# Three changes to the norms of a two-block network: residual stages make the statistics, two norms share one input pass, cross-attention's keys are multiplied first

## The chip, the cores and the metric

The kernel runs on one core of one Trainium2 chip. The metric is the device time of one execution in microseconds (us), smaller being better. TensorE does the matrix products, ScalarE, VectorE and GpSimd do the elementwise work, SyncE issues the loads. In the profile they are PE (its weight loads PEld), ACT, DVE, POOL and SP.

## What is computed

The reference is a network of two blocks over 512 tokens with 1024 features, in float32. Cut to what bears on this change, it is:

```python
def rms_norm(x, gain):
    return x * lax.rsqrt(jnp.mean(x * x, axis=-1, keepdims=True) + RMS_EPS) * gain

# first block
for layer in range(2):
    xn = rms_norm(x, mix_norm[layer])
    x = x + mixer(xn) @ w_out                # two kinds of attention, then an mLSTM
    x = x + cross_attention(rms_norm(x, xattn_norm[layer]), rms_norm(mem, mem_norm[layer]))
    x = x + conv_ffn(rms_norm(x, ffn_norm[layer]))
x = rms_norm(x, final_norm)
# second block
h = rms_norm(x, g_mix) * (1 + scale) + shift
proj = h @ w_in                              # then two recurrences, and a merge into y
x = x + gate * (merged @ w_out)
h2 = rms_norm(x, g_ffn) * (1 + scale2) + shift2
x = x + gate2 * mixture_of_experts(h2)
```

Between the end of the first block and the start of the second one norm follows directly on another: `final_norm` and then `g_mix`.

## The kernel before

All activations lie in SBUF with the features on the 128 partitions: `g.x` is eight tiles (`KT`) of 128 x 512, tile k holding features 128k to 128k+127 of all 512 tokens. The program is a row of stages written out by hand. Each stage is one block of its own: every engine runs its own list of instructions, waits for the others through semaphores, and all engines meet at the end of the block before the next stage starts on any of them.

A product in float32 accuracy is made of three fast ones (lines 220 to 222). Each operand is cut into a rounded part `hi` (a copy on ACT) and a rest `lo` (the whole less the rounded part, subtracted on POOL or DVE). So before a product can start, its weights need one ACT copy (1.9 us for 128 x 2048) and one POOL subtraction, and each tile of the input needs an ACT copy and a subtraction.

A norm (`class Norm`) is a chain over four engines. ACT squares the eight tiles of x into two buffers (L264). PE sums each over the partitions with a matrix of 1/1024 (L293, four small products a tile, into 32 rows each of bank 7); the square of tile k waits until the sum of tile k-2 is made. ACT takes the root (L270), DVE the reciprocal (L309), PE spreads the result over all partitions (L302), and DVE multiplies each tile of x by its gain and by the spread bank (L313, L321). Where products follow, ACT rounds each tile (L277), and the rests of the even tiles are made on DVE (L317) and of the odd tiles on POOL (L328).

The stages in question:

- `stage_dense_residual` (seven times) accumulates an output product in all eight banks, and in its last step DVE adds bank m to tile m of x as soon as it is complete (L553, L555).
- `stage_cross_attention` (twice). Before its first head, PE's list is: sums of the norm, keys of head 0 (48 products with the memory input), the spread, values of head 0, queries of head 0. ACT's list is: round the KEY weights, round the memory tiles, squares, root, round the VALUE weights, round the QUERY weights, round the eight tiles of the input. POOL subtracts for KEY and VALUE, then for the odd tiles. DVE subtracts the memory tiles, then the QUERY weights, then takes the reciprocal.
- `stage_ffn_up` (twice), `stage_mlstm` and `stage_router` start with the same norm. In `stage_ffn_up` POOL's list is: weights of slot 0, weights of slot 1, odd tiles; ACT's list is: round slot 0, squares, root, round slot 1, round the tiles. The router's stage also issues the loads of the first four experts' weights when it starts.
- `stage_norm` is a stage of its own that applies `final_norm` to x in place. `stage_recurrent_in` follows it: a second norm with shift, then a rounding and a rest for each tile, then 20 products of 24 pieces in four banks.

## Time and profile before

| | |
|---|---|
| median of 3 runs | 2862.37 us (2857.76 to 2865.11) |
| the profiled execution's own time | 2864.57 us |
| its span in the profile | 2862.7 us |
| PE busy | 2532.1 us, 88% of the span |
| DVE busy | 1187.8 us, 41% |
| POOL busy | 969.4 us, 34% |
| ACT busy | 951.6 us, 33% |

The span runs from the first instruction to the last; the 1.9 us between it and the execution's own time lie around it. PE is busy for most of the span, so what matters is where it is not: at the starts of stages, where it waits for the norm and the first rests. The busy shares are means over stages with different limits, and the norms take part in only eight short stretches of 10 to 30 us each. The timeline of these stretches, engine by engine, is the view to read.

### The profile page before, as it was taken

The page shows a single profiled execution, that of the slowest core. Times are in us where ns is not written, and L with a number is a line of the kernel's source. Part 1 is how long each engine was busy: PE and PEld are TensorE (multiplying, and loading weights), DVE is VectorE, ACT ScalarE, POOL GpSimd, SP SyncE. Part 2 cuts the span into 40 slices and gives each one's busy share as a digit, 9 for nine tenths or more (in the row PEclk, how much of TensorE's full clock was granted, in tenths as well). Part 3 has the DMA queues.
Part 4 walks back from the last instruction along what each step waited for, and adds up shares of the span by engine and source line. Part 5 has one row for each costly group of instructions (what it writes and reads, how often), then busy time and mean ns, then how long its engine had stood idle before and what let it go on. Part 6 is the DMA issues. An engine that isn't in the chain of part 4 may idle for free. (4 is left out here: it accounts for less than half of the span.)

```text
span 2862.7 us, 38472 instructions
## 1 busy us (share of the span) xinstructions
PE 2532.1 (88%) x14946; PEld 1859.2 (65%) x14946; DVE 1187.8 (41%) x1597; ACT 951.6 (33%) x1351; POOL 969.4 (34%) x466
## 2 busy tenths in 40 slices
PE   8998898899988899889889989889877698589996
PEld 5776686688767577577668877667576587233334
DVE  5533522466544523352356654433744513411113
ACT  4443432444322433242244442243422322211112
POOL 5221422344376231232234436432121333133320
PEclk9999899899999899889989999889999899699998
DMA  3111221222265111122122226422001121599993
GB/s 124 67 45 45 103 89 52 89 95 88 73 235 205 45 45 44 58 102 76 59 97 95 89 97 233 138 74 81 1 4 47 44 88 59 216 364 365 363 358 117
DMA packets 76279, 333.85 MB, mean 117 GB/s; under 512 B 17114, under 2 KB 21210, under 8 KB 51802
## 3 DMA queue, kind: packets, MB, share of 16 engines
q1 hardware_dynamic: 62336, 313.98, 30.0%
q0 software_dynamic: 13824, 18.19, 1.8%
q8 instruction: 88, 1.44, 0.2%
q14 instruction: 31, 0.25, 0.0%
HBM read 372.67 MB, written 16.78 MB: 136 GB/s over the span
## 5 line engine op out<-in xcount | busy, mean ns | idle before, releaser
L517 POOL TENSOR_TENSOR dense_w_lo<-weights,dense_w_hi 128x1024 fp32r<-128x1024 f32 x84 | 203.4, 2424 | 460.1 <-ACT dense_w_hi L508 460.1
L220 PE MATMUL bank<-dense_s_hi,dense_w_hi 128*128 128x512 f32 x672 | 270.1, 402 | 60.8 <-DVE dense_s_lo L478 31.0
L221 PE MATMUL bank<-dense_s_lo,dense_w_hi 128*128 128x512 f32 x672 | 266.9, 397 | 0.0
L222 PE MATMUL bank<-dense_s_hi,dense_w_lo 128*128 128x512 f32 x672 | 266.5, 397 | 0.0
L508 ACT ACTIVATE dense_w_hi<-weights 128x1024 fp32r<-128x1024 f32 x84 | 88.8, 1058 | 345.4 <-PE bank L222 319.3
L220 PEld LDWEIGHTS bank<-dense_s_hi,dense_w_hi 128*128 128x128 f32 x672 | 129.8, 193 | 98.2 <-issue 37.7
L1276 DVE TENSOR_TENSOR hidden<-up_y 128x512 f32 x44 | 158.3, 3597 | 64.6 <-ACT up_y L1238 64.0
L222 PE MATMUL bank<-xn_r,weights_r 128*128 128x512 f32 x448 | 176.2, 393 | 0.0
L1659 DVE SCALAR_TENSOR_TENSOR xn<-mix,xn 128x1024 f32<-128x1024 f32 x64 | 114.7, 1792 | 126.2 <-DMA mix<-in_modulation 113.0
L1253 POOL TENSOR_TENSOR mix_r<-weights,mix_r 128x2048 fp32r<-128x2048 f32 x22 | 101.4, 4609 | 162.3 <-ACT mix_r L1226 162.3
L2819 PE MATMUL bank<-moe_weights,mix 128*64 128x512 f32 x320 | 147.2, 612 | 7.6 <-DMA experts_more_up<-in_experts_up,moe_more_up 7.6
L220 PE MATMUL bank<-xn_r,mix_r 128*128 128x512 f32 x352 | 141.9, 403 | 8.3 <-DVE up_xn_lo_r L317 8.1
L222 PEld LDWEIGHTS bank<-dense_s_hi,dense_w_lo 128*128 128x128 f32 x672 | 129.4, 193 | 28.0
L1253 POOL TENSOR_TENSOR up_w_lo<-weights,up_w_hi 128x2048 fp32r<-128x2048 f32 x22 | 101.3, 4605 | 135.9 <-ACT up_w_hi L1226 135.9
L221 PEld LDWEIGHTS bank<-dense_s_lo,dense_w_hi 128*128 128x128 f32 x672 | 129.9, 193 | 26.4
L222 PE MATMUL bank<-xn_r,mix_r 128*128 128x512 f32 x352 | 140.3, 399 | 0.0
L221 PE MATMUL bank<-up_xn_lo_r,mix_r 128*128 128x512 f32 x352 | 139.8, 397 | 0.0
L222 PE MATMUL bank<-xn_r,up_w_lo 128*128 128x512 f32 x352 | 139.5, 396 | 0.0
L220 PE MATMUL bank<-xn_r,up_w_hi 128*128 128x512 f32 x352 | 139.0, 395 | 0.0
L221 PE MATMUL bank<-up_xn_lo_r,up_w_hi 128*128 128x512 f32 x352 | 137.3, 390 | 0.0
L478 DVE TENSOR_TENSOR dense_s_lo<-mix,dense_s_hi 128x512 fp32r<-128x512 f32 x32 | 78.1, 2451 | 112.9 <-ACT dense_s_hi L509 112.9
L1232 ACT ACTIVATE up_y<-bank,vecs 128x512 f32<-128x512 f32 x88 | 68.5, 779 | 169.3 <-PE bank L222 159.2
(643 smaller groups left out, 6080.1 us busy)
## 6 DMA issues: line engine op xcount, KB each, us to landing
weights<-in_w_up SPq DMA_DIRECT2D x44, 1024.0 KB, 4.8
moe_weights<-in_experts_up SPq DMA_DIRECT2D x40, 1024.0 KB, 15.0
mix<-in_modulation SPq DMA_DIRECT2D x64, 512.0 KB, 4.9
weights<-in_w_xattn SPq DMA_DIRECT2D x24, 1024.0 KB, 4.9
weights<-in_experts_up SPq DMA_DIRECT2D x24, 1024.0 KB, 9.3
weights<-in_w_down SPq DMA_DIRECT2D x44, 512.0 KB, 3.8
moe_weights<-in_experts_down SPq DMA_DIRECT2D x40, 512.0 KB, 9.9
weights<-in_w_attn SPq DMA_DIRECT2D x8, 1536.0 KB, 6.5
```

The source lines that it names most:

```text
L220: nc.tensor.matmul(out, left.hi, right.hi, start=first, stop=False)
L221: nc.tensor.matmul(out, left.hi, right.lo, start=False, stop=False)
L222: return nc.tensor.matmul(out, left.lo, right.hi, start=False, stop=last)
L478: eng.tensor_tensor(s[b].lo[:, :], src[:, tile, :].rearrange("p a n -> p (a n)"), s[b].hi[:, :], ALU.subtract).then_inc(s_split, 1)
L508: nc.scalar.activation(w[b].hi[:, :], units.rows(b, 0, D, 0, D), ACT.Copy).then_inc(w_rounded, 1)
L517: nc.gpsimd.tensor_tensor(w[b].lo[:, :], units.rows(b, 0, D, 0, D), w[b].hi[:, :], ALU.subtract).then_inc(w_split, 1)
L1232: nc.scalar.activation(y[:, b, :], g.bank[b][:, :], ACT.Identity, scale=tap(2, i, b), bias=tap(3, i, b)).then_inc(now_done, 1)
L1253: nc.gpsimd.tensor_tensor(w[s].lo, units.rows(s, 0, KT * W, 0, KT * W), w[s].hi, ALU.subtract).then_inc(w_split, 1)
L1276: nc.vector.tensor_tensor(h[:, bass.ds(2 * i + b // 2, 1), :], y[:, b - 1, :], y[:, b, :], ALU.mult).then_inc(h_done, 1)
L1659: g.nc.vector.scalar_tensor_tensor(self.product, self.rows[j % self.PLACES], 1.0, self.c, ALU.mult, ALU.mult, accum_out=g.mod[:, self.firs ...
L2819: mm = nc.tensor.matmul(g.bank[2 + n % 2][half, :], xt[n % 2][:, k, half], w[k // 4][:, k % 4 * 2 * FE:(k % 4 + 1) * 2 * FE], start=(k == ...
```

## The change

First, a residual stage can make the statistics of the x that it has just produced (`class Statistics`): squares, sums, root, reciprocal and spread all run at its end, and the next stage finds the spread factor in bank 7 (`early=IN_BANK`) and only scales. This is done ahead of both `stage_ffn_up`, `stage_mlstm`, `stage_recurrent_in` and `stage_router`; the two residual stages ahead of cross-attention keep `early=False`.

Second, the two norms ahead of the recurrent products become one pass. The last residual stage sums two sets of squares, those of x and those of x times `final_norm`, and from both makes the factor of the final norm (bank 6) and the product of both factors (bank 7). `stage_norm` is gone.

Third, in cross-attention PE's list begins with the keys of head 0, and the sums of the norm come behind them; the spread stands behind the first half of the values. The lists of the other engines in this stage are unchanged.

The diff, cut to its core (the flags' names and the class's declarations left out):

```diff
@@ class Norm: scalar_squares, tensor_means, tensor_spread (each)
+        if self.early:
+            return
@@ class Statistics (new), run at the end of the residual stage
+    def scalar(self, act):
+        nc.scalar.activation(g.std[:, 3 * P:3 * P + 1], g.eps[:, 0:1], ACT.Sqrt).then_inc(self.table, 1)
+        for k in range(KT):
+            act.wait_ge(self.read, k + 1)
+            if k >= 2:
+                act.wait_ge(self.summed, k - 1)
+            if self.gain is None:
+                nc.scalar.activation(g.square[:, k % 2, :], g.x[:, k, :], ACT.Square).then_inc(self.squared, 1)
+                continue
+            nc.scalar.activation(g.square[:, k % 2, :], g.x[:, k, :], ACT.Square, scale=self.gain[:, k:k + 1]).then_inc(self.squared, 1)
+            if k % 2 == 0:
+                if k >= 4:
+                    act.wait_ge(self.plain_summed, k - 3)
+                nc.scalar.activation(self.plain[k // 2 % 2], g.x[:, k, :], ACT.Square).then_inc(self.plain_act, 1)
...
+    def gpsimd(self, pool):
+        for k in range(1, KT, 2):
...
+            self.g.nc.gpsimd.tensor_tensor(self.plain[2 + k // 2 % 2], self.g.x[:, k, :], self.g.x[:, k, :], ALU.mult).then_inc(self.plain_pool, 1)
...
+    def tensor(self, pe):
...
+        for k in range(KT):
+            pe.wait_ge(self.squared, k + 1)
+            if self.gain is None:
+                means(self.S1, g.square[:, k % 2, :], k).then_inc(self.summed, 1)
+                continue
+            means(self.S2, g.square[:, k % 2, :], k).then_inc(self.summed, 1)
+            pe.wait_ge((self.plain_act, self.plain_pool)[k % 2], k // 2 + 1)
+            means(self.S1, self.plain[k % 2 * 2 + k // 2 % 2], k).then_inc(self.plain_summed, 1)
...
+        pe.wait_ge(self.inverted, 2)
+        widen(self.WIDE, g.rstd[:, 2 * P:3 * P])
+        widen(self.WIDE1, g.rstd[:, 0:P])
@@ stage_cross_attention, PE
             pe.sem_inc(mixed, 1)
+            keys(0, first=True)
             norm.tensor_means(pe)
-            pe.wait_ge(mem_split, KT)
-            keys(0)
-            norm.tensor_spread(pe)
             values(0, first=True)
@@ values
+                    if first and t == 0:
+                        norm.tensor_spread(pe)
@@ stage_recurrent_in, ACT
-            norm.scalar_squares(act)
-            norm.scalar_root(act)
-            norm.scalar_rest(act)
             for k in range(KT):
-                act.wait_ge(norm.xn_ready, k + 1)
-                nc.scalar.activation(xn[k].hi, g.xn[:, k, :], ACT.Copy).then_inc(x_rounded, 1)
-            round_weights(0, 1)
+                act.wait_ge(scaled, k + 1)
+                nc.scalar.activation(xn[k].hi, g.xn[:, k, :], ACT.Identity, bias=shift[:, k:k + 1]).then_inc(x_rounded, 1)
+                if k == 1:
+                    round_weights(0, 1)
+            for k in range(KT):
+                act.wait_ge(x_split, k + 1)
+                nc.scalar.activation(g.xn[:, k, :], g.xn[:, k, :], ACT.Identity, bias=shift[:, k:k + 1])
@@ stage_recurrent_in, DVE
-            norm.vector(dve)
+            def rest(k):
+                dve.wait_ge(x_rounded, k + 1)
+                nc.vector.scalar_tensor_tensor(xn[k].lo, g.xn[:, k, :], shift[:, k:k + 1], xn[k].hi, ALU.add, ALU.subtract).then_inc(x_split, 1)
             for k in range(KT):
-                dve.wait_ge(x_rounded, k + 1)
-                nc.vector.tensor_tensor(xn[k].lo, g.xn[:, k, :], xn[k].hi, ALU.subtract).then_inc(x_split, 1)
+                nc.vector.scalar_tensor_tensor(g.xn[:, k, :], g.x[:, k, :], both_gains[:, k:k + 1], g.bank[Statistics.WIDE][:, :],
+                                               ALU.mult, ALU.mult).then_inc(scaled, 1)
+                if k >= 1:
+                    rest(k - 1)
+            rest(KT - 1)
+            for k in range(KT):
+                nc.vector.scalar_tensor_tensor(g.x[:, k, :], g.x[:, k, :], final[:, k:k + 1], g.bank[Statistics.WIDE1][:, :], ALU.mult, ALU.mult)
```

How the orders move, at three places. First PE's list at the start of the first cross-attention stage. Before, behind the branch into the stage (names: `square` the squares of x, `cross_mem_hi` and `cross_w_hi` the rounded memory input and KEY weights, `stds` the inverse root):

```order
L455 UNCONDITIONAL_BRANCH
L1000 UNCONDITIONAL_BRANCH
L293 MATMUL bank<-square,mean_all 32x128 x32
L220 MATMUL bank<-cross_mem_hi,cross_w_hi 128x256
L221 MATMUL bank<-xattn_mem_lo_r,cross_w_hi 128x256
```

And after the change, the last products of the keys and what follows them:

```order
L220 MATMUL bank<-cross_mem_hi,cross_w_hi 128x256
L221 MATMUL bank<-xattn_mem_lo_r,cross_w_hi 128x256
L222 MATMUL bank<-cross_mem_hi,weights_r 128x256
L300 MATMUL bank<-square,mean_all 32x128 x32
L220 MATMUL bank<-cross_w_hi,cross_mem_hi 128x256
```

The 32 sums have moved from ahead of the 48 products of the keys to behind them; the values (`cross_w_hi` on the left) follow at once, and the spread (L302 before, L311 now) stands behind their first half.

Second ACT's list over the border from the residual stage of the first cross-attention into the first `stage_ffn_up`. Before:

```order
L509 ACTIVATE dense_s_hi<-mix 128x512
L455 UNCONDITIONAL_BRANCH
L1219 UNCONDITIONAL_BRANCH
L1226 ACTIVATE mix_r<-weights 128x2048
L260 ACT_TABLE_LOAD
L260 ACTIVATE stds<-eps 128x1
L264 ACTIVATE square<-x 128x512 x8
L270 ACTIVATE stds<-bank,eps 128x128
L1226 ACTIVATE up_w_hi<-weights 128x2048
L277 ACTIVATE xn_r<-up_xn_lo 128x512 x8
```

And now (L564 and L1339 are the branches between the stages):

```order
L619 ACTIVATE dense_s_hi<-mix 128x512
L476 ACT_TABLE_LOAD
L476 ACTIVATE stds<-eps 128x1
L482 ACTIVATE square<-x 128x512 x8
L492 ACTIVATE stds<-bank,eps 128x128
L564 UNCONDITIONAL_BRANCH
L1339 UNCONDITIONAL_BRANCH
L1346 ACTIVATE mix_r<-weights 128x2048
L1346 ACTIVATE up_w_hi<-weights 128x2048
L282 ACTIVATE xn_r<-up_xn_lo 128x512 x8
```

The squares and the root stand ahead of the border, and both roundings of weights now stand behind them, next to each other.

Third DVE's list at the start of `stage_recurrent_in`. Before (`xn_lo` is the rest of a tile, `mix_r` its rounded part):

```order
L1790 TENSOR_SCALAR rec_keep<-vecs 128x12
L1791 SCALAR_TENSOR_TENSOR recurrent_in_small<-vecs 128x4
L309 RECIPROCAL stds<-stds 128x128
L321 SCALAR_TENSOR_TENSOR xn<-x,gains,bank 128x512 x8
L1796 TENSOR_TENSOR recurrent_in_xn_lo<-xn,mix_r 128x512 x8
```

And now (`both_gains` is the product of the two gains):

```order
L1888 TENSOR_SCALAR rec_keep<-vecs 128x12
L1889 SCALAR_TENSOR_TENSOR recurrent_in_small<-vecs 128x4
L1891 TENSOR_TENSOR recurrent_in_both_gains<-gains,vecs 128x8
L1898 SCALAR_TENSOR_TENSOR xn<-x,recurrent_in_both_gains,bank 128x512 x2
L1896 SCALAR_TENSOR_TENSOR recurrent_in_xn_lo<-xn,mod,mix_r 128x512
L1898 SCALAR_TENSOR_TENSOR xn<-x,recurrent_in_both_gains,bank 128x512
L1896 SCALAR_TENSOR_TENSOR recurrent_in_xn_lo<-xn,mod,mix_r 128x512
```

Before, eight scalings stood ahead of eight rests. Now a scaling and a rest alternate, and the eight scalings of x by the final norm follow them.

## Rows read from the trace of the kernel before

**Rows 1.** Timeline, 513 to 550 us: start, length, engine, line, operation, idle before.

```profile
518.09 0.39 PE L221 MATMUL bank<-dense_s_lo,dense_w_hi 128*128 128x512 f32 x1
...
518.32 0.39 PE L222 MATMUL bank<-dense_s_hi,dense_w_lo 128*128 128x512 f32 x1
...
519.80 1.91 ACT L1226 ACTIVATE mix_r<-weights 128x2048 fp32r<-128x2048 f32 x1 [10.36 <-PEq L455]
...
524.52 1.15 ACT L264 ACTIVATE square<-x 128x512 f32<-128x512 f32 x2 [0.25 <-PE bank L293]
...
525.20 1.18 PE L293 MATMUL bank<-square,mean_all 128*32 128x128 f32 x16 [0.23 <-ACT square L264]
...
531.59 4.50 POOL L1253 TENSOR_TENSOR up_w_lo<-weights,up_w_hi 128x2048 fp32r<-128x2048 f32 x1 [5.19 <-ACT up_w_hi L1226]
...
532.77 1.41 DVE L313 SCALAR_TENSOR_TENSOR up_xn_lo<-x,vecs,bank 128x512 f32<-128x512 f32 x2 [2.17 <-PE bank L302]
...
544.71 0.39 PE L222 MATMUL bank<-xn_r,mix_r 128*128 128x512 f32 x1
```

**Rows 2.** Timeline of the first cross-attention stage's start, 311 to 354 us.

```profile
313.70 4.50 POOL L1118 TENSOR_TENSOR weights_r<-weights,cross_w_hi 128x2048 fp32r<-128x2048 f32 x1 [10.32 <-ACT cross_w_hi L1075]
...
323.37 0.58 PE L220 MATMUL bank<-cross_mem_hi,cross_w_hi 128*128 128x256 f32 x1
...
323.51 0.37 ACT L270 ACTIVATE stds<-bank,eps 128x128 f32<-128x128 f32 x1 [0.77 <-PE bank L293]
...
325.85 4.62 POOL L1118 TENSOR_TENSOR weights_r<-weights,cross_w_hi 128x2048 fp32r<-128x2048 f32 x1 [7.65 <-ACT cross_w_hi L1075]
...
330.72 0.28 PE L222 MATMUL bank<-cross_mem_hi,weights_r 128*128 128x256 f32 x1
...
335.34 1.41 DVE L313 SCALAR_TENSOR_TENSOR xattn_xn_lo<-x,vecs,bank 128x512 f32<-128x512 f32 x2 [1.87 <-PE bank L302]
...
343.64 1.29 POOL L328 TENSOR_TENSOR xattn_xn_lo_r<-xattn_xn_lo,xn_r 128x512 fp32r<-128x512 f32 x1 [0.74 <-ACT xn_r L277]
...
353.16 0.60 ACT L1080 ACTIVATE cross_qT<-bank 128x512 f32<-128x512 f32 x1 [3.61 <-PE bank L222]
```

**Rows 3.** Busy time by stretch (instructions in brackets), with granted clock, DMA share, GB/s.

```profile
323.00:327.00 4.00, 4.00 (x25) 3.63 (x18) 0.00 (x0) 3.49 (x3) 1.15 (x1) 0.50 0.00 0
```

**Rows 4.** Timeline of the second cross-attention stage's start, 1230 to 1290 us.

```profile
1235.06 4.53 POOL L1118 TENSOR_TENSOR weights_r<-weights,cross_w_hi 128x2048 fp32r<-128x2048 f32 x1 [10.32 <-ACT cross_w_hi L1075]
...
1243.45 0.37 ACT L270 ACTIVATE stds<-bank,eps 128x128 f32<-128x128 f32 x1 [0.77 <-PE bank L293]
```

**Rows 5.** Timeline of the mLSTM stage's start, 924 to 942 us.

```profile
924.46 0.39 PE L222 MATMUL bank<-dense_s_hi,dense_w_lo 128*128 128x512 f32 x1
...
936.39 4.52 POOL L1505 TENSOR_TENSOR weights_r<-weights,mlstm_w_hi 128x2048 fp32r<-128x2048 f32 x1 [9.50 <-ACT mlstm_w_hi L1452]
...
939.01 2.44 DVE L317 TENSOR_TENSOR mlstm_xn_lo_r<-mlstm_xn_lo,xn_r 128x512 fp32r<-128x512 f32 x1
```

**Rows 6.** Timeline of the two norms ahead of the recurrent products, 1841 to 1888 us.

```profile
1841.70 0.39 PE L222 MATMUL bank<-dense_s_hi,dense_w_lo 128*128 128x512 f32 x1
...
1851.11 0.37 ACT L270 ACTIVATE stds<-bank,eps 128x128 f32<-128x128 f32 x1 [0.77 <-PE bank L293]
...
1854.63 5.36 DVE L321 SCALAR_TENSOR_TENSOR x<-x,vecs,bank 128x512 f32<-128x512 f32 x8 [2.17 <-PE bank L302]
...
1860.28 1.91 ACT L1748 ACTIVATE recurrent_in_w_hi<-weights 128x2048 fp32r<-128x2048 f32 x1 [8.80 <-PEq L1598]
...
1887.23 0.69 ACT L1764 ACTIVATE rec_rkv<-bank,rec_keep 128x512 f32 x1 [1.81 <-PE bank L222]
```

**Rows 7.** Timeline at the start of the router stage, TensorE and VectorE.

```profile
2436.26 0.39 PE L222 MATMUL bank<-dense_s_hi,dense_w_lo 128*128 128x512 f32 x1
...
2448.77 5.36 DVE L321 SCALAR_TENSOR_TENSOR xn<-x,gains,bank 128x512 f32<-128x512 f32 x8 [2.17 <-PE bank L302]
```

**Rows 8.** Busy time by stretch after the experts' first weight loads.

```profile
2476.00:2486.00 10.00, 1.46 (x7) 1.32 (x7) 7.35 (x33) 0.00 (x0) 0.00 (x0) 0.50 0.01 2
```

More of the change, by code:

```diff
@@ L244, in __init__ @@
         self.table = g.flag(ctx, "root_table")
-        self.rstd = g.rstd if early else self.bank
+        self.rstd = g.rstd if early == IN_SBUF else self.bank
         self.scaled = g.flag(ctx, "scaled")
@@ L289, in tensor_means @@
         g = self.g
+        if self.early:
+            return
         for k in range(KT):
@@ L298, in tensor_spread @@
         g = self.g
+        if self.early:
+            return
         pe.wait_ge(self.inverted, 1)
@@ L452, in stage_dense_residual @@
+def stage_dense_residual(g, units, coming, src, gate=None, columns=None, gain=None, early=True):
     nc = g.nc
@@ L461, in stage_dense_residual @@
         beside = Modulation(g, ctx, *columns) if columns else None
+        statistics = Statistics(g, ctx, read, gain) if early else None
         block = ctx.enter_context(nc.Block())
@@ L510, in _ @@
             steps(act, step, beside.scalar if beside else None)
+            if early:
+                statistics.scalar(act)
         @block.gpsimd
@@ L522, in _ @@
             steps(pool, step)
+            if early:
+                statistics.gpsimd(pool)
         @block.tensor
@@ L537, in _ @@
             steps(pe, step)
+            if early:
+                statistics.tensor(pe)
         @block.vector
@@ L555, in _ @@
                     nc.vector.scalar_tensor_tensor(here, g.bank[m][:, :], gate[:, m:m + 1], here, ALU.mult, ALU.add).then_inc(read, 1)
+            if early:
+                statistics.vector(dve)
             if beside:
@@ L600, in stage_attention @@
         w_rounded, w_split, passed = sem("w_rounded"), sem("w_split"), sem("passed")
-        norm = Norm(g, ctx, g.cols("mix_norm0", KT), lo=two_names(nc, ctx, "attention_xn_lo", [P, KT, T]), early=True)
+        norm = Norm(g, ctx, g.cols("mix_norm0", KT), lo=two_names(nc, ctx, "attention_xn_lo", [P, KT, T]), early=IN_SBUF)
         xn = norm.split
@@ L1004, in keys_values, with keys @@
                 values(i, first)
-            def keys(i):
+            def keys(i, first=False):
                 pe.wait_ge(w_split[KEY], i + 1)
@@ L1009, in keys @@
                     for k in range(KT):
+                        if first and m == 0:
+                            pe.wait_ge(mem_split, k + 1)
                         c = k * HD + m * P
@@ L1181, in stage_ffn_up @@
         y = sb("y", [P, 4, T])
-        norm = Norm(g, ctx, g.cols(f"ffn_norm{layer}", KT), lo=two_names(nc, ctx, f"up{layer}_xn_lo", [P, KT, T]))
+        norm = Norm(g, ctx, g.cols(f"ffn_norm{layer}", KT), lo=two_names(nc, ctx, f"up{layer}_xn_lo", [P, KT, T]), early=IN_BANK)
         done, now_done, tap1_done, conv_done, gelu_done, h_done = (
@@ L1290, in stage_mlstm @@
         sem, sb = g.stage(ctx, "mlstm")
-        norm = Norm(g, ctx, g.cols("mix_norm1", KT), lo=two_names(nc, ctx, "mlstm_xn_lo", [P, KT, T]))
+        norm = Norm(g, ctx, g.cols("mix_norm1", KT), lo=two_names(nc, ctx, "mlstm_xn_lo", [P, KT, T]), early=IN_BANK)
         w_rounded, w_split = [[sem(f"w_{what}{s}") for s in range(3)] for what in ("rounded", "split")]
@@ L1592, in _ @@
                       .then_inc(mixed, 1)
-def stage_norm(g, gain, coming, shift=None, out=None):
-    nc = g.nc
-    with ExitStack() as ctx:
-        norm = Norm(g, ctx, gain, shift, out)
-        block = ctx.enter_context(nc.Block())
-        @block.sync
-        def _(sp):
-            first_loads(sp, coming)
-        @block.tensor
-        def _(pe):
-            norm.tensor(pe)
-        @block.scalar
-        def _(act):
-            norm.scalar(act)
-        @block.vector
-        def _(dve):
-            norm.vector(dve)
 class Modulation:
@@ L1703, in stage_recurrent_in @@
         sem, sb = g.stage(ctx, "recurrent_in")
-        norm = Norm(g, ctx, g.gains[:, 0, :], g.mod[:, 0:KT])
+        both_gains = sb("both_gains", [P, KT])
+        shift, final = g.mod[:, 0:KT], g.cols("final_norm", KT)
+        scaled, gains_ready = sem("scaled"), sem("gains_ready")
         xn_lo = sb("xn_lo", [P, KT, T], F32R)
@@ L1729, in _ @@
         def _(pe):
-            norm.tensor(pe)
             with pe.Fori(0, units.n) as i:
@@ L2484, in stage_router @@
         sem, sb = g.stage(ctx, "router")
-        norm = Norm(g, ctx, g.gains[:, 1, :], g.mod[:, 24:24 + KT])
+        norm = Norm(g, ctx, g.gains[:, 1, :], g.mod[:, 24:24 + KT], early=IN_BANK)
         turned, row_read, stored, logits_done, step, to_exp, exp_done = (
@@ L3152, in build @@
         stage_attention(g, U["w_attn"], U["w_attn_out"])
-        stage_dense_residual(g, U["w_attn_out"], U["w_xattn0"], g.mix)
+        stage_dense_residual(g, U["w_attn_out"], U["w_xattn0"], g.mix, early=False)
         for layer in range(2):
@@ L3156, in build @@
                 stage_mlstm(g, U["w_mlstm"], U["w_mlstm_out"])
-                stage_dense_residual(g, U["w_mlstm_out"], U["w_xattn1"], g.mix)
+                stage_dense_residual(g, U["w_mlstm_out"], U["w_xattn1"], g.mix, early=False)
             stage_cross_attention(g, U[f"w_xattn{layer}"], U[f"w_xattn_out{layer}"], layer)
```

66 lines of the change are left out of this document (62 added, 4 removed).

## Prediction

> **What bounds the kernel now.** I read the page first: PE is busy for 88% of the span, the next engine for 41%. So the time outside PE's work is what a change can win or lose, and the norms sit exactly there: at a stage's start PE has nothing else to do. I then read the timeline over the borders between stages, one engine at a time. [rows 1] show one of them. PE's last product of a residual stage ends at 518.71 (518.32 + 0.39), the first products of the next stage's first bank end at 545.10, and between them lies the norm: squares in pairs (ACT squares two tiles in 1.15 us, PE sums two in 1.18, each waits for the other), then root, reciprocal and spread, until DVE scales at 532.77. But from 532.77 to 545.10 another chain runs, which is no part of the statistics: POOL's weight subtraction (4.50 us), the odd tiles behind it in POOL's list, and 24 products. The question for each stage is which of the two chains ends last, and what the moved border does to the second one.
>
> One thing decides it. [rows 5]: POOL's weight subtraction runs from 936.39 to 940.91, and DVE's rest of a tile, started at 939.01, takes 2.44 us and ends at 941.45; the undisturbed length of a DVE instruction of this size is about 0.7 us (two scalings in 1.41, [rows 1]). It did its work after POOL had finished: 940.91 + 0.54. So I count a DVE subtraction with both inputs in SBUF as held back until POOL's instruction ends. DVE's scalings, which read a bank, keep their 0.7 us beside POOL's 4.50 [rows 1]. The Trainium skill says so as a rule ("SBUF — State Buffer", section "Who interferes with whom"): a DVE instruction with two SBUF inputs contends with a GpSimd instruction that reads SBUF, and the loser blocks for the whole instruction. Were it a shared bandwidth instead, the recurrent term below would be larger by some 7 us and the forecast 2868. The trace has it by the rule.
>
> **The statistics inside the residual stage.** Squares 0 and 1 need only DVE's first two additions and are made while PE is still multiplying. From PE's end the chain starts at the third square: sum 0 takes about 0.45, so square 2 starts 0.54 after PE's end. In [rows 1] that square starts at 524.52 and the scaling at 532.77, 8.25 later. So the spread is complete 8.8 us after PE's last product. The border itself costs 0.3 (DVE ends at 1854.63 + 5.36 = 1859.99, the next stage starts at 1860.28 [rows 6]). DVE scales 9.1 us after PE's end; before it was 14.1 in `stage_ffn_up` and 12.1 in the router [rows 1, 7].
>
> **Both `stage_ffn_up`: +3.0 us each.** The stage's own work now starts at 518.71 + 9.1 = 527.8 instead of 519.80 [rows 1], and its weights with it: the 1.91 us rounding of slot 0 and the 4.5 us subtraction used to lie under the norm. Now ACT rounds slot 0 until 529.8 and slot 1 until 531.7, and only then tiles; POOL subtracts slot 0 until 534.4 and, at once, slot 1. DVE's first rest gets in between them (0.5), so slot 1 ends at 539.4, and only then come the odd tiles in POOL's list: tile 1 at 541.1 (1.3, and 0.4 for DVE's next rest). Tile 0 alone is multiplied early. From 541.1 PE has seven tiles of three products. At full clock a product follows the last after 0.23 us (518.09 to 518.32 [rows 1]), so 0.68 a tile; after a gap the clock is half: [rows 3] show granted clock 0.50 (1.2 of 2.4 GHz) with PE busy all of the first 4 us behind a norm. Three tiles at 1.36, four at 0.68: 547.9, with the last product's tail 548.1, against 545.1. Without DVE's intrusions it is 547.0, so +1.9 to +3.0; I take +3.0, the sum with the intrusions seen.
>
> **mLSTM: 0 (-0.5 to +0.5).** PE's end is 924.85 [rows 5], so DVE could scale at 934.0; before it did so at about 937.6 (two scalings ahead of 939.01). But VALUE is rounded only in the stage: from 934.0 the gates' rounding (0.3), VALUE's (1.9) and POOL's subtraction (4.5) end at 940.7 to 941.0, before at 940.91 [rows 5]. DVE's first rest ends behind it both times.
>
> **Router: -3.0.** Nothing in it waits for weights. PE's end 2436.65, scaling then at 2445.8, before 2448.77 [rows 7]. The experts' first loads start 8 us later; DMA is idle from 2476 to 2486 (share 0.01 [rows 8]) while DVE is still routing, so the cover is 10 us or more and this costs nothing; without it the loads would cost up to their 8.
>
> **The recurrent input: -7.4 (-5.5 to -15).** PE's end is 1842.09. PE makes 16 sets of sums instead of 8; a set is 0.59 in [rows 1] (1.18 for two), back to back perhaps less, and ACT has 9 squares of 0.57 left behind PE's end: 5.2 to 9.4, I take 7.6. Root, reciprocal and spread together take 3.5 (1851.11 to 1854.63 [rows 6]); here each stands twice, with three small DVE products that I put at 1.1 with their hops: 8.1. Border 0.3: the stage starts at 1858.1, not 1860.28. In it: ACT rounds slot 0 in 1.9, POOL subtracts it until 1864.6, and rest 0 on DVE (both inputs in SBUF) waits for that: 1865.2. Slot 1 has been rounded meanwhile, POOL takes it at once until 1869.7, and rest 1 is held to 1870.2. Then scaling and rest alternate, 1.42 a tile: rest 7 at 1878.8, first bank complete at 1879.8, against 1887.2 (ACT reads it at 1887.23 [rows 6]). DVE's eight scalings of x (5.4) and ACT's eight shifts are new behind that; they have the 16 us that PE needs for the next three banks.
>
> **Cross-attention: +7.8 and +8.4.** Before, PE made the sums until 323.4 and then the keys until 331.0 (323.37 to 330.72 + 0.28 [rows 2], 7.6 us). The keys can't start before POOL's subtraction ends at 318.20, and the first memory rest comes 0.35 behind it: 318.6. They gain 4.8 us there. But the sums now start only at 326.2, squares 2 to 7 wait for them, and by the same 5.3 us from PE's end to the root as above (squares 0 and 1 lie ready) the root stands at 331.4 instead of 323.51: +7.9. And ACT's list has VALUE and QUERY behind the root. So everything that [rows 2] show behind 323.51 moves by 7.9: POOL's VALUE subtraction to 333.8-338.4, where values can start; reciprocal ready at 341.4. The spread, now behind 24 products of the values (about 4.5 us with the clock at half for most of them, as in [rows 3]), comes at 343.0 and the scaling at 345.0 instead of 335.34: +9.7. The last odd tile is ready at 344.93 + 9.7 = 354.6 and the first 24 query products end with it, at 355.4; the next 24 (5.4) end at 360.9, against 353.1 [rows 2]: +7.8. The early keys give nothing back, since PE waits later for the tiles. In the second stage the root was earlier relative to the start: keys from 1239.9 (POOL's end 1239.59 + 0.35), root at 1252.8, before 1243.45 [rows 4]: +9.3 where the first had +7.9. Before, the first half of the queries ended some 3 us behind the last tile; that slack absorbs part, and I take +8.4. Ends for each: +7 (the keys run at full clock sooner), +12 (the clock stays at half through the query products, which now wait for tiles).
>
> **Sum.** 3.0 + 3.0 + 0 - 3.0 - 7.4 + 7.8 + 8.4 = +11.8 us on the profiled execution's 2864.57: 2876.4. That execution was 2.2 us above the median; on the median it gives 2874.2. I predict 2875.
>
> **Rivals.** (1) **The starts carry through** (faster). If the first products followed the scaling by what they do now (12.3 us in `stage_ffn_up`), each stage would win what its scaling wins: 4.9, 4.9, 3.6, 3.0, and the recurrent input 13 (stage start 2.2 earlier, norm chain of 11 gone); less 16.2 in cross-attention: -13, or 2849. It needs POOL's weight subtractions to be no part of the path; it decides if slot 1 of `stage_ffn_up` is split by about 534, and [rows 5] speak against that. Chance 0.1. (2) **The recurrent input wins its upper end** (same): rests not held behind POOL's second subtraction, first bank complete at 1872.3: -15 and a sum of +4, 2867. With the lower ends in the up stages +2. Chance 0.22. (3) **Cross-attention costs little** because keys hide under ACT's and POOL's first work and PE has less left to do: it would need ACT's VALUE and QUERY roundings ahead of the root. They stand behind it, so +16 falls to near 0 only if the sums are not late: sum -4, 2858. Chance 0.06. (4) **The clock stays low** through the query products of both stages: +8 more, 2883. Chance 0.1. My forecast, +8.6 to +17: 0.52.
>
> **Numbers.** About 0.3% (8.6 us) is what a measurement of this kernel can tell from no change. Faster: rival 1 and a share of 3, 0.12. Same: rival 2, the rest of 3 and the low edge of mine, 0.26. Slower: 0.62. The bounds of the terms add to -1 and +23 over the median, 2861 to 2885; I widen the lower end to 2857 for part of rival 3: 2857 to 2885.
>
> **What would show it.** Right: in the first cross-attention stage the root stands about 8 us later from the stage's start and DVE scales about 10 us later; in `stage_ffn_up` PE idles between tile 0 and tile 1 with POOL subtracting slot 1; the first recurrent bank is complete about 38 us behind PE's last product ahead of it (45.1 before); the mLSTM's first rest still ends half a microsecond behind POOL. Wrong: sums in the cross-attention stage that are not late, or a DVE rest of 0.7 us that lies inside a POOL subtraction.

## The result, and the profile after

The changed kernel takes 2873.63 us (median of 6 runs, 2870.93 to 2875.73), the kernel before 2862.47 us in the runs beside it. The ratio is 1.004, with a 95% interval of 1.0027 to 1.0053: 11 us slower, 8 to 15 by the interval. The forecast was 2875, and +11.8 us as a sum of terms. One of the nine executions of experiment 1 below took 9979.84 us at a mean granted clock of 0.53 and is left out of its ratio; every other execution of this document counts.

The share of PE hardly moved (first part of the page: engine, busy us, share of the span, instructions), so the difference must be looked for at the borders:

```profile
PE 2529.4 (88%) x14946; PEld 1861.9 (65%) x14946; DVE 1205.8 (42%) x1601; ACT 949.8 (33%) x1346; POOL 975.1 (34%) x470
```

**Cross-attention.** The timeline of the changed kernel at the start of the first such stage, which ACT enters at 311.52 (before at 311.61). These rows answer to [rows 2]:

```profile
318.54 0.55 PE L220 MATMUL bank<-cross_mem_hi,cross_w_hi 128*128 128x256 f32 x1 [8.05 <-DVE xattn_mem_lo_r L1285]
326.75 0.65 PE L300 MATMUL bank<-square,mean_all 128*32 128x128 f32 x16
331.29 0.37 ACT L275 ACTIVATE stds<-bank,eps 128x128 f32<-128x128 f32 x1 [0.55 <-PE bank L300]
333.63 4.50 POOL L1238 TENSOR_TENSOR weights_r<-weights,cross_w_hi 128x2048 fp32r<-128x2048 f32 x1 [15.52 <-ACT cross_w_hi L1195]
338.19 0.58 PE L220 MATMUL bank<-cross_w_hi,cross_mem_hi 128*128 128x256 f32 x1 [6.96 <-POOL weights_r L1238]
343.47 1.42 PE L311 MATMUL bank<-stds,ident 128*128 128x128 f32 x8
344.94 1.40 DVE L322 SCALAR_TENSOR_TENSOR xattn_xn_lo<-x,vecs,bank 128x512 f32<-128x512 f32 x2 [3.79 <-PE bank L311]
353.23 1.29 POOL L337 TENSOR_TENSOR xattn_xn_lo_r<-xattn_xn_lo,xn_r 128x512 fp32r<-128x512 f32 x1 [0.75 <-ACT xn_r L282]
361.14 0.60 ACT L1200 ACTIVATE cross_qT<-bank 128x512 f32<-128x512 f32 x1 [3.90 <-PE bank L222]
```

The keys start at 318.54, when POOL and the first memory rest are done. The sums come behind them, at 326.75, and so the root stands at 331.29 where it stood at 323.51. POOL's VALUE subtraction, behind the rounding in ACT's list that is behind the root, runs from 333.63 (before 325.85), and PE idles 6.96 us for it. From the stage's first instruction to the second read of the queries it is now 49.62 us, before 41.55: +8.07. In the second such stage it is 49.57 against 41.01: +8.56.

**`stage_ffn_up`.** The timeline of the changed kernel; these rows answer to [rows 1]. PE's last product ends at 525.60 + 0.39 = 525.99:

```profile
525.60 0.39 PE L222 MATMUL bank<-dense_s_hi,dense_w_lo 128*128 128x512 f32 x1
526.47 3.62 ACT L482 ACTIVATE square<-x 128x512 f32<-128x512 f32 x6 [3.17 <-PE bank L513]
534.60 1.40 DVE L322 SCALAR_TENSOR_TENSOR up_xn_lo<-x,vecs,bank 128x512 f32<-128x512 f32 x2 [2.54 <-PEq L564]
536.65 4.51 POOL L1373 TENSOR_TENSOR mix_r<-weights,mix_r 128x2048 fp32r<-128x2048 f32 x1 [17.86 <-ACT mix_r L1346]
538.82 2.88 DVE L326 TENSOR_TENSOR up_xn_lo_r<-up_xn_lo,xn_r 128x512 fp32r<-128x512 f32 x1 [2.82 <-ACT xn_r L282]
541.11 4.98 POOL L1373 TENSOR_TENSOR up_w_lo<-weights,up_w_hi 128x2048 fp32r<-128x2048 f32 x1
541.85 0.77 PE L220 MATMUL bank<-xn_r,mix_r 128*128 128x512 f32 x1 [7.67 <-DVE up_xn_lo_r L326]
547.82 0.80 PE L220 MATMUL bank<-xn_r,mix_r 128*128 128x512 f32 x1 [4.35 <-POOL up_xn_lo_r L337]
555.31 1.28 ACT L1352 ACT_TABLE_LOAD   x1 [3.77 <-PE bank L222]
```

DVE scales 8.6 us behind PE's end instead of 14.1, and still the first bank is later. POOL goes from slot 0 to slot 1 at once. DVE's rest of tile 0 ends at 541.70, half a microsecond behind POOL's slot 0, and PE idles 4.35 us between tile 0 and tile 1 with POOL on slot 1. A measure for the stage that holds in all kernels: from DVE's first addition in the residual stage to ACT's table load behind the first bank. It is 34.04 us (34.00 in the second such stage), before 31.36 in both: +2.68 and +2.64.

**Recurrent input.** The timeline of the changed kernel, from the end of the new statistics; these rows answer to [rows 6]:

```profile
1862.56 0.39 PE L222 MATMUL bank<-dense_s_hi,dense_w_lo 128*128 128x512 f32 x1
...
1869.60 0.37 ACT L495 ACTIVATE stds<-bank,eps 128x128 f32<-128x128 f32 x1 [0.83 <-PE bank L513]
1877.38 1.91 ACT L1845 ACTIVATE recurrent_in_w_hi<-weights 128x2048 fp32r<-128x2048 f32 x1 [5.34 <-PEq L564]
1879.46 4.51 POOL L1881 TENSOR_TENSOR weights_r<-weights,recurrent_in_w_hi 128x2048 fp32r<-128x2048 f32 x1 [12.27 <-ACT recurrent_in_w_hi L1845]
1879.93 4.59 DVE L1896 SCALAR_TENSOR_TENSOR recurrent_in_xn_lo<-xn,mod,mix_r 128x512 fp32r<-128x512 f32 x1 [0.75 <-ACT mix_r L1850]
1883.93 4.97 POOL L1881 TENSOR_TENSOR recurrent_in_w_lo<-weights,recurrent_in_w_hi 128x2048 fp32r<-128x2048 f32 x1
1885.10 4.35 DVE L1896 SCALAR_TENSOR_TENSOR recurrent_in_xn_lo<-xn,mod,mix_r 128x512 fp32r<-128x512 f32 x1
1890.03 0.74 DVE L1896 SCALAR_TENSOR_TENSOR recurrent_in_xn_lo<-xn,mod,mix_r 128x512 fp32r<-128x512 f32 x1
1897.55 0.39 PE L222 MATMUL bank<-mix_r,weights_r 128*128 128x512 f32 x1
1909.27 0.69 ACT L1862 ACTIVATE rec_rkv<-bank,rec_keep 128x512 f32 x1 [3.13 <-PE bank L222]
```

The same instruction, the rest of one tile, takes 4.59 and 4.35 us while POOL subtracts and 0.74 behind it. The first bank is complete at about 1897.9, 35.0 us behind PE's last product (45.1 before). From DVE's first addition in the residual stage to ACT's third read it is 51.04 us, before 60.97: -9.9.

**mLSTM and router.** In the mLSTM stage the first rest ends at 950.92, 0.54 behind POOL, just as in [rows 5]; its first gate bank is read 35.09 us behind the residual stage's first addition, before 35.31: -0.2.

```profile
945.88 4.50 POOL L1625 TENSOR_TENSOR weights_r<-weights,mlstm_w_hi 128x2048 fp32r<-128x2048 f32 x1 [1.60 <-ACT mlstm_w_hi L1572]
946.25 4.67 DVE L326 TENSOR_TENSOR mlstm_xn_lo_r<-mlstm_xn_lo,xn_r 128x512 fp32r<-128x512 f32 x1 [1.23 <-ACT xn_r L282]
```

In the router the scaling stands 13.5 us behind the first addition instead of 16.8, and the logits are read 29.66 us behind it, before 32.80: -3.1.

The stages add up to 8.07 + 8.56 + 2.68 + 2.64 - 9.9 - 0.2 - 3.1 = +8.8 us (the parts are rounded); the timed difference is 11, and 8.8 lies in its interval. The two cross-attention terms are too small when they are read at this place, and the section on why the prediction was right comes back to them.

### The profile page after: what moved, and what is told of

It reads as the page before. It is cut to its first block and busy times, and to the rows that moved or that the text cites. A ratio compares the mean times of both kernels' runs of the same rounds, so it can differ in the third digit from the quotient of the medians.

```text
span 2869.6 us, 38502 instructions
## 1 busy us (share of the span) xinstructions
PE 2529.4 (88%) x14946; PEld 1861.9 (65%) x14946; DVE 1205.8 (42%) x1601; ACT 949.8 (33%) x1346; POOL 975.1 (34%) x470
```

## The experiments

All were timed against the kernel before, in five rounds; a ratio's interval is given in brackets. The changed kernel stands at 1.0040, and between two ratios a difference is uncertain by about 5 us, the two half widths (0.0012 and 0.0013) combined. The stretches at the stages' starts repeat better in the traces, but not all equally well. Where the lists are the same, `stage_ffn_up` and the recurrent input differ by 0.2 us or less between kernels, cross-attention by up to 0.9 (49.09 to 49.95), the mLSTM stage by 0.7 (34.39 to 35.09) and the router by 2.3 (27.36 to 29.66). So what a part costs is read from its stage, and the timing says whether the whole follows.

**1. Cross-attention's list as before.**

```diff
+            norm.tensor_means(pe)
+            pe.wait_ge(mem_split, KT)
             keys(0)
-            norm.tensor_means(pe)
+            norm.tensor_spread(pe)
             values(0, first=True)
```

> The changed kernel with PE's list in both cross-attention stages as it was before (sums, keys, spread, values); all else as changed. Theory (the late sums make the root late, and everything behind the root with it): the two stages measured +8.0 and +8.6 in the traces, so this is 16.6 us faster than the changed kernel, 2857 us, and 5 us faster than before. In the first such stage the root stands 12.0 us behind ACT's first instruction instead of 19.8. Rival (most of the slowing comes from elsewhere, for instance a lower clock after the new borders): less than 8 us faster than the changed kernel, 2866 or more.

Ratio 0.9974 [0.9962, 0.9986], 19 us below the changed kernel and 7 below the one before. The root stands at 324.36 with ACT entering at 312.46, so 11.9 us behind (19.8 in the changed kernel); the two stages have 41.51 and 41.16 us again. The slowing sat in this list. By the second read of the queries it is 8.1 and 8.4 us. It is more when the count goes on to the first addition of the residual stage behind: 205.9 us in both stages here and 215.5 in both of the changed kernel, 9.6 each, and 19.2 together is what the timing has. The rest of the change alone is faster than before.

**2. VALUE and QUERY rounded ahead of the squares**, keys still first.

```diff
+            round_weights(0, VALUE)
+            round_weights(0, QUERY)
             norm.scalar_squares(act)
             norm.scalar_root(act)
-            round_weights(0, VALUE)
-            round_weights(0, QUERY)
```

> The changed kernel, but in cross-attention ACT rounds the VALUE and QUERY weights ahead of the squares, not behind the root; PE's list (keys ahead of the sums) stays as changed. Theory (the late root costs because ACT's list has both roundings behind it, and POOL's and DVE's subtractions behind those): the root still stands about 19.8 us behind ACT's first instruction, but POOL subtracts VALUE 10 us earlier, the spread comes at 335, DVE scales at 336.5 instead of 344.9, and each stage is 9 us shorter than in the changed kernel: 2856 us. Rival (the lateness of the root alone costs it: reciprocal, spread, scaling and tiles follow it by fixed times): the scaling comes no earlier than 341 and each stage gains 4 us or less: 2866 or more.

Ratio 0.9992 [0.9983, 1.0001], 14 us below the changed kernel. The stages have 43.60 and 43.54 us, so each won 6.0, not 9. The timeline shows what took the other 3:

```profile
313.64 9.17 POOL L1238 TENSOR_TENSOR weights_r<-weights,cross_w_hi 128x2048 fp32r<-128x2048 f32 x2 [10.33 <-ACT cross_w_hi L1195]
313.80 11.30 DVE L1285 TENSOR_TENSOR xattn_mem_lo_r<-xattn_mem_lo,cross_mem_hi 128x256 fp32r<-128x256 f32 x8
323.15 0.58 PE L220 MATMUL bank<-cross_mem_hi,cross_w_hi 128*128 128x256 f32 x1 [3.58 <-DVE xattn_mem_lo_r L1285]
335.03 0.37 ACT L275 ACTIVATE stds<-bank,eps 128x128 f32<-128x128 f32 x1 [0.55 <-PE bank L300]
```

With VALUE rounded early POOL does both subtractions in one go, and DVE's memory rests, which have two SBUF inputs, are held behind both, one rest behind each subtraction: eight of them take 11.30 us instead of the 6.97 or 6.98 of the kernels whose POOL pauses after KEY. PE waits another 3.58 us within the keys, and the root comes 23.5 us behind ACT's start, not 19.8. The theory holds in its direction (the lateness of the weights was most of the price, although the root is now even later), and the same mechanism that I had counted elsewhere was missed here.

**3. Early statistics undone ahead of both `stage_ffn_up`.**

```diff
-        norm = Norm(g, ctx, g.cols(f"ffn_norm{layer}", KT), lo=..., early=IN_BANK)
+        norm = Norm(g, ctx, g.cols(f"ffn_norm{layer}", KT), lo=...)
-            stage_dense_residual(g, U[f"w_xattn_out{layer}"], U[f"w_up{layer}"], g.mix)
+            stage_dense_residual(g, U[f"w_xattn_out{layer}"], U[f"w_up{layer}"], g.mix, early=False)
```

> The changed kernel with the early statistics undone ahead of both ffn_up stages alone. Theory (each lost 2.7 us in the traces since the weights' work that lay under the norm now stands behind it): 5.4 us faster than the changed kernel, 2868 us. Rival (the scaling that comes 5.5 us earlier is worth its 5 us and the loss shown in the trace is the clock's): 5 us or more slower than the changed kernel, 2878.

Ratio 1.0025 [1.0016, 1.0035], 4 us below the changed kernel, a difference that the timing alone could not tell from none; the stages have 31.37 and 31.36 us again. By the trace the early scaling did cost 2.7 us each, as read.

**4. In `stage_ffn_up` the tiles ahead of slot 1.**

```diff
             norm.scalar_root(act)
-            round_weights(0, 1)
             norm.scalar_rest(act)
+            round_weights(0, 1)
...
             rest(0, 0)
-            rest(0, 1)
             norm.gpsimd(pool)
+            rest(0, 1)
```

> The changed kernel, but in both ffn_up stages ACT rounds the tiles ahead of slot 1, and POOL subtracts the odd tiles ahead of slot 1. Theory (tile 1 waits for POOL's subtraction of slot 1, 4.98 us, and for no more): tile 1 is multiplied 5.3 us earlier, DVE's rests are held back once and not twice, and each stage is 5 us shorter than in the changed kernel: 2863.5 us; slot 1 is ready at about 551, still ahead of bank 2. Rival (ACT's and DVE's own pace for the tiles, or slot 1 now late for bank 2, takes its place): 1.5 us or less for each stage, 2870 or more.

Ratio 0.9998 [0.9988, 1.0008], 12 us below the changed kernel. The measure of the stage is 29.13 us in both, 4.9 less than in the changed kernel and 2.2 less than before:

```profile
538.57 4.50 POOL L1373 TENSOR_TENSOR mix_r<-weights,mix_r 128x2048 fp32r<-128x2048 f32 x1 [17.87 <-ACT mix_r L1346]
538.95 4.67 DVE L326 TENSOR_TENSOR up_xn_lo_r<-up_xn_lo,xn_r 128x512 fp32r<-128x512 f32 x1 [1.01 <-ACT xn_r L282]
543.03 1.73 POOL L337 TENSOR_TENSOR up_xn_lo_r<-up_xn_lo,xn_r 128x512 fp32r<-128x512 f32 x1
544.97 0.69 DVE L326 TENSOR_TENSOR up_xn_lo_r<-up_xn_lo,xn_r 128x512 fp32r<-128x512 f32 x1
...
551.68 4.63 POOL L1373 TENSOR_TENSOR up_w_lo<-weights,up_w_hi 128x2048 fp32r<-128x2048 f32 x1 [0.62 <-ACT up_w_hi L1346]
552.32 1.28 ACT L1352 ACT_TABLE_LOAD   x1 [0.82 <-PE bank L222]
```

DVE is held once, to 543.62; the odd tiles follow at DVE's pace, and slot 1 is ready at 556.31, ahead of bank 2.

**5. In the recurrent input slot 1 rounded behind the eighth tile.**

```diff
-                if k == 1:
+                if k == KT - 1:
                     round_weights(0, 1)
```

> The changed kernel, but in the recurrent input ACT rounds slot 1 of the weights behind the eighth tile, not behind the second. Theory (a DVE rest with two SBUF inputs is held back until POOL's instruction ends): rest 1 no longer lies behind POOL's second subtraction, it takes 0.7 us instead of 4.35, tile 1 is multiplied 3.7 us earlier and the first bank is complete about 4 us earlier; slot 1 is ready at about the time that bank 2 wants it: 4 us faster than the changed kernel, 2868 us. Rival (DVE and POOL share a bandwidth, and rest 1 was long for its own reasons): the bank comes 1 us earlier or not, and slot 1 is now late: 2872 or more. If slot 1 is late for bank 2, its price is at most 3 us.

Ratio 1.0027 [1.0018, 1.0036], 4 us below the changed kernel, again less than the timing can tell. From the first addition to the third read it is 47.34 us instead of 51.04: 3.7 won.

```profile
1879.44 4.58 DVE L1896 SCALAR_TENSOR_TENSOR recurrent_in_xn_lo<-xn,mod,mix_r 128x512 fp32r<-128x512 f32 x1 [0.75 <-ACT mix_r L1850]
...
1884.60 0.74 DVE L1896 SCALAR_TENSOR_TENSOR recurrent_in_xn_lo<-xn,mod,mix_r 128x512 fp32r<-128x512 f32 x1
...
1894.02 4.64 POOL L1881 TENSOR_TENSOR recurrent_in_w_lo<-weights,recurrent_in_w_hi 128x2048 fp32r<-128x2048 f32 x1 [10.55 <-ACT recurrent_in_w_hi L1845]
```

This is the cleanest test of the hold: the second rest, the same instruction on data of the same size, went from 4.35 to 0.74 us when POOL's second subtraction was moved away from it; the first one, still beside POOL's first, kept 4.58.

**6. The two norms ahead of the recurrent products as before** (`stage_norm` and the second norm put back, the statistics of that residual stage off).

> The changed kernel with the two norms ahead of the recurrent products as they were before (a stage for the final norm, then the second norm in the recurrent input's stage). Theory (the one pass is worth what the traces show between them, 9.9 us): 9.9 us slower than the changed kernel, 2881.8 us. Rival (the pass is worth its forecast only, 7.4): 2879.3. Rival (it is worth 15, and other places lose more than read): 2887.

Ratio 1.0071 [1.0057, 1.0086], 9 us above the changed kernel; the stretch is 60.99 us again. The traces' 9.9 fits; the timing can't tell it from 7.4.

**7. The first experiment, with the reciprocal ahead of the QUERY subtraction on DVE.**

```diff
-            rest(0)
-            norm.vector(dve)
+            norm.vector(dve, lambda: rest(0))
```

The norm calls what it is given between its reciprocal and its first scaling.

> The kernel with cross-attention's PE list as before (the first experiment), and there DVE takes the reciprocal ahead of the QUERY subtraction instead of behind it. Theory (that subtraction has two SBUF inputs, lies behind POOL's VALUE subtraction until 333.4, and PE then idles 2.4 us for the reciprocal): the spread follows the keys without a gap, DVE scales at 333.5 instead of 335.8 in the first such stage, and each stage is 2.4 us shorter: 4.8 us faster than the first experiment, 2849.8 us on the same footing. Rival (PE has the same work left, and the tiles' pace sets the end): under 1 us for each stage, 2853 or more.

Ratio 0.9949 [0.9936, 0.9961]: 15 us below the kernel before, 7 below the first experiment. The stages have 37.17 and 35.70 us, 4.3 and 5.5 less than in the first experiment, about twice what I had expected. (Counted to the first addition of the next residual stage it is 201.8 and 201.7 instead of 205.9: 4.1 and 4.1.) In the timeline of the first experiment, first stage:

```profile
328.36 5.10 DVE L1250 TENSOR_TENSOR weights_r<-weights,cross_w_hi 128x2048 fp32r<-128x2048 f32 x1 [6.67 <-ACT cross_w_hi L1195]
333.38 0.94 DVE L318 RECIPROCAL stds<-stds 128x128 f32<-128x128 f32 x1
334.37 1.42 PE L311 MATMUL bank<-stds,ident 128*128 128x128 f32 x8 [2.36 <-DVE stds L318]
335.83 1.41 DVE L322 SCALAR_TENSOR_TENSOR xattn_xn_lo<-x,vecs,bank 128x512 f32<-128x512 f32 x2 [1.51 <-PE bank L311]
```

and in the seventh:

```profile
323.88 0.95 DVE L318 RECIPROCAL stds<-stds 128x128 f32<-128x128 f32 x1 [3.09 <-ACT stds L275]
327.47 5.10 DVE L1252 TENSOR_TENSOR weights_r<-weights,cross_w_hi 128x2048 fp32r<-128x2048 f32 x1 [2.64 <-ACT cross_w_hi L1197]
330.76 1.05 PE L311 MATMUL bank<-stds,ident 128*128 128x128 f32 x8
332.50 1.39 DVE L324 SCALAR_TENSOR_TENSOR xattn_xn_lo<-x,vecs,bank 128x512 f32<-128x512 f32 x2
```

The idle 2.36 us are gone, and so are 3.17 us ahead of the spread at 1254.39 in the second stage. The rest goes with the clock. Busy time by stretch (PE, PEld, DVE, ACT, POOL, then granted clock, DMA share, GB/s), first experiment and then seventh:

```profile
332.00:336.00 4.00, 1.64 (x11) 1.63 (x11) 2.49 (x3) 0.00 (x0) 0.00 (x0) 0.89 0.66 227
336.00:340.00 4.00, 4.00 (x26) 4.00 (x25) 3.92 (x7) 2.53 (x4) 1.30 (x1) 0.68 0.08 35
```

```profile
332.00:336.00 4.00, 4.00 (x36) 4.00 (x35) 3.92 (x7) 1.93 (x4) 1.30 (x1) 1.00 0.75 262
336.00:340.00 4.00, 4.00 (x26) 3.52 (x25) 3.96 (x6) 2.45 (x4) 2.56 (x2) 1.00 0.31 78
```

With the gap the granted clock of the next 4 us is 0.68; without it, it stays at 1.00. In the second stage it is 0.54 from 1253 to 1257 us and 0.61 from there to 1261, and in the seventh experiment 1.00 over the like stretch. An estimate of what PE lost, its busy time in these stretches times the missing share of the clock, is 1.5 and 2.8 us; the stages won 2.0 and 2.3 us beyond the gap. No run has the gap without the lower clock, so the split between them is argued from these numbers.

**8. All four lists mended**: the changed kernel with experiments 4, 5 and 7.

> The changed kernel with four lists put in another order: cross-attention's PE list as before and its reciprocal ahead of the QUERY subtraction, odd tiles ahead of slot 1 in ffn_up, slot 1 behind the tiles in the recurrent input. If the terms add: 2871.9 - 17.3 - 4.8 - 11.0 - 4.0 = 2834.8 us, 25 us faster than before (ratio 0.991). If each of them only moves a wait to the next border: 2845 or more.

2830.43 us, ratio 0.9892 [0.9878, 0.9907]: 31 us below the kernel before, and the fastest kernel of this study. The parts add: 0.9949 - 0.0042 (experiment 4 against the changed kernel) - 0.0013 (experiment 5) = 0.9894.

**9. The eighth, with the early statistics undone ahead of both `stage_ffn_up`** (the edit of experiment 3).

> The kernel with all four lists mended, and the early statistics undone ahead of both ffn_up stages alone (tiles stay ahead of slot 1). Theory (with the tiles ahead of slot 1 the first bank waits for POOL's subtraction of slot 0 when the statistics are early, and for the norm when they are not, and both stand about 15 us behind PE's end; the whole win in ffn_up is the order of the lists): within 3 us of the mended kernel, ratio to before 0.988 to 0.990. Rival (once slot 1 is out of the way the start that comes 5.5 us earlier carries through): 8 to 11 us slower than the mended kernel, ratio 0.992 to 0.993.

2832.60 us, ratio 0.9911 [0.9897, 0.9924]; against the eighth the medians differ by 2.2 us and the ratios by 5.4, above the 0.990 that the theory allowed, and the interval still reaches the rival's 0.992. So the timing doesn't decide. The trace does: the stages have 29.63 us each where the eighth has 29.12 and 29.11, so 0.5 us is what the early statistics are worth there, once the list is in order. The rival's 8 to 11 us would have to stand in these two stages, and they do not.

**10. The kernel before with two of the lists alone** (the reciprocal in cross-attention, the tiles ahead of slot 1).

> The kernel before with two of the mended lists and nothing of the change: in cross-attention the reciprocal ahead of the QUERY subtraction, in ffn_up the tiles ahead of slot 1. Theory (these two orders are worth the same without the change): 7.2 us from cross-attention (the two experiments on it) and 6.6 from ffn_up (the tiles first gained 12.0, the early statistics had cost 5.4): 2847.7 us on 2861.5, ratio 0.9952. Rival (the order in ffn_up pays only where the statistics are early, since before them the norm covered slot 1): ratio 0.9975.

Ratio 0.9973 [0.9961, 0.9985], 8 us below. The rival's number, but only half its reason. In the trace `stage_ffn_up` has 29.62 us in both, so 1.74 won each: 3.5 us, not 6.6. I had added the timed differences of experiments 3 and 4, whose uncertainty is as large as the term. Cross-attention won 4.4 and 5.3 in the trace by the second read. That makes 13.2 us; the interval ends at 11.1. Counted to the next residual stage's first addition, the second cross-attention stage won only 3.9 (201.8 instead of 205.7; the first one had 208.1 before, 2.2 more than the same lists in experiment 1). With 3.9 for each the sum is 11.3, at the interval's end.

**11. Early statistics undone ahead of the mLSTM stage and the router.**

> The changed kernel with the early statistics undone ahead of the mLSTM stage and ahead of the router. Theory (the traces show 0.2 us won in the mLSTM stage, where the first rest ends behind POOL's VALUE subtraction either way, and 3.4 us in the router, where nothing waits for weights): 3.6 us slower than the changed kernel, ratio to before 1.0052. In the mLSTM stage DVE reads the first gate bank 35.3 us behind DVE's first addition of the residual stage, as in the changed kernel (35.1). Rival (the mLSTM stage wins its earlier scaling, 3.6 us, too): ratio 1.0065.

Ratio 1.0058 [1.0044, 1.0071], 5 us above the changed kernel. In the trace the mLSTM stretch is 35.31 us (changed 35.09), the router's 33.01 (29.66): 0.2 and 3.4, as in the theory. Over all the traces, early statistics are worth 0.2 to 0.9 us in the mLSTM stage (34.39 to 35.09 with them, 35.30 to 35.31 without) and at least 3.1 in the router (27.36 to 29.66, and 32.80 to 33.01).

## Why the prediction was right, and where it was off

| term | forecast | in the traces |
|---|---|---|
| both `stage_ffn_up` | +3.0, +3.0 | +2.68, +2.64 |
| mLSTM | 0 | -0.2 |
| router | -3.0 | -3.1 |
| recurrent input | -7.4 | -9.9 |
| cross-attention | +7.8, +8.4 | +8.07, +8.56 |
| sum | +11.8 | +8.8 (timed +11, 8 to 15) |

The stages came out as forecast, and the total was closer than its terms deserve: the recurrent input gave 2.5 us more than forecast and cross-attention, counted to its end, cost 3.0 more, and the two misses cancel. That part of the agreement is luck. One slip of arithmetic is in the range: the terms' upper ends add to +22, not +23.

**Rests held behind POOL.** The argument rested on one row of before [rows 5]. The trace after shows it again in each stage where a rest lies beside POOL's subtraction (2.88 us in `stage_ffn_up`, 4.67 in the mLSTM stage, 4.59 and 4.35 in the recurrent input), and experiment 5 shows that it is POOL's instruction that does it: 4.35 us with it, 0.74 without. The section "Who interferes with whom" of the page "SBUF — State Buffer" in the Trainium skill has this as its rule (a VectorE instruction with two SBUF inputs against a GpSimd instruction that reads SBUF), and the runs agree. The instructions of DVE that read a bank (the scalings, 1.40 for two) kept their length beside POOL, as in the forecast. Rival 1 fell by this.

**Both `stage_ffn_up`.** Every step came as written: scaling 8.6 behind PE's end (forecast 9.1), PE idle between tile 0 and tile 1 for POOL's slot 1, which DVE's rest made longer (4.98). The 0.5 earlier start of the scaling is about what the term is smaller by. Experiments 3, 4 and 9 show the whole: the early statistics are worth 0.5 us with the tiles first and cost 2.7 with slot 1 first.

**Recurrent input.** The mechanism was right, the size off by 2.5 us. The statistics took less: the sums and squares end with the root at 6.65 us behind PE's end instead of 7.6, the root to the spread 7.5 instead of 8.1, so the stage starts at 14.4 instead of 16.0. In the stage scaling and rest take 1.32 us a tile, not 1.42, and no scaling stands ahead of the last rest: rest 7 ends 7.5 us behind rest 1, not 8.6. These 1.6 and 1.1 us are the difference between the 35.0 us of the first bank and the 38 of the forecast. Rival 2 asked for rests that are not held; the rests were held, and the -9.9 is inside the term's range without it.

**Cross-attention.** Keys 318.54 (318.6), sums 326.75 (326.2), root 331.29 (331.4), VALUE from 333.63 (333.8), scaling 344.94 (345.0), last odd tile at 354.52 (354.6), second read 361.14 (360.9). Up to this read the term was right. Its size was not: the forecast ended at the second read of the queries, and 1.2 to 1.5 us more were lost behind it, 9.6 in all where +7.8 and +8.4 were forecast. Rival 3 needed the roundings ahead of the root; experiment 2 made just that, and the cost fell from 8.07 to 2.05 us, not to near 0, for the memory rests were then held. Rival 4, a clock at half through the queries, did not come: the granted clock is 1.00 from 345 to 361 us and from 1275 to 1289.

**What the starts of the stages leave out.** The traces have +8.8 by the measures above and the timing +11. Most of the gap lies behind the second read of cross-attention's queries. The first additions of the residual stages ahead of and behind the first cross-attention, in the changed kernel and then in experiment 1, whose lists there are those of before:

```profile
305.77 5.45 DVE L669 TENSOR_TENSOR x<-bank,x 128x512 f32<-128x512 f32 x8 [1.94 <-PE bank L222]
521.27 5.45 DVE L669 TENSOR_TENSOR x<-bank,x 128x512 f32<-128x512 f32 x8 [1.94 <-PE bank L222]
```

```profile
306.71 5.45 DVE L669 TENSOR_TENSOR x<-bank,x 128x512 f32<-128x512 f32 x8 [1.94 <-PE bank L222]
512.61 5.45 DVE L669 TENSOR_TENSOR x<-bank,x 128x512 f32<-128x512 f32 x8 [1.94 <-PE bank L222]
```

That is 215.5 us against 205.9, and in the second stage the same. In all traces with the changed list it is 214.9 to 215.9. From 54 to 48 us ahead of the later addition the granted clock is 0.50 in both stages of the changed kernel, and 0.73 and 0.75 in experiment 1; no run was made for this last part, so the clock is its likely cause and not a shown one. With 9.6 us for each stage the terms add to +11.3.

The profiled executions of the changed kernel and the one before differ by less, 6.9 us of span. They differ also where nothing was changed. The whole mLSTM stage, counted from the first addition of the residual stage ahead of it to that of the one behind, takes 304.4 us in one and 307.1 in the other, but so it does in experiments 8 and 9, which have the same lists there. The expert stage of the changed kernel is 3 us shorter: there PE's products of one group take 600 ns on average where they took 612. What makes these stretches vary is open. A pair of profiles would have given too small a loss; this is why stages were compared.

## What to carry to other kernels

Before a norm, a root or any small chain is moved, look at what stands behind it in each engine's list: here the weights behind the root were 6 of the 8 us that a cross-attention stage lost, and in `stage_ffn_up` the order of the lists was worth 4.9 us with the early statistics and 1.7 without them, the early statistics themselves 0.5 at best. Keep long GpSimd instructions away from the moment at which VectorE must deliver its first results from SBUF, and put the one whose result is needed last behind those. A short wait of TensorE in front of a row of products can cost more than its length, when the clock falls with it: here 2.4 and 3.2 us idle, 4.1 won in each stage when all of it is counted. And count a stage to its end: what is lost or won at its start can change further on.

## What the runs showed of the hardware

- A rest on DVE that meets POOL's subtraction ends about half a microsecond behind it (0.54 in `stage_ffn_up` and in the mLSTM stage). When POOL goes straight on, one instruction of DVE gets in between and the next rest is held by the next subtraction: 4.59 and then 4.35 us in the recurrent input, and 11.30 us for eight memory rests beside two subtractions in a row, 6.97 beside one (experiments 2 and 7).
- It costs POOL something too. Where DVE's instruction slips in between two of POOL's, POOL's second took 4.97 and 4.98 us instead of 4.50 to 4.64, and a tile's subtraction 1.73 instead of 1.29.
- A square on ACT with a scale per partition took 0.71 to 0.72 us, one without 0.61 to 0.62.
